# Three 256-column products per chunk become one of 512 columns and one of 256, their halves added on VectorE

**Trace summary.** The page is one execution under the profiler, slowest core; times in us unless marked ns, Lnnn a source line. Parts: engine busy times, 40 slices in busy tenths (PEclk is TensorE's granted clock), DMA queues, the critical chain, the costliest instruction groups (busy, mean ns, idle before and its releaser), DMA issues.

```text
span 3447.7 us, 39349 instructions
## 1 busy us (share of the span) xinstructions
PE 3045.8 (88%) x14780; PEld 2324.4 (67%) x14780; DVE 2475.6 (72%) x3458; ACT 1174.4 (34%) x1805; POOL 605.8 (18%) x692
## 2 busy tenths in 40 slices
PE   5899999999989998999799998799999997656665
PEld 1577887456768787659699898788888886222223
DVE  7888986556766765547664545588898997788886
ACT  1432323233233233133554635344444443111111
POOL 1000000000000000000000000022122213677773
PEclk9999999999989999999899999999999999788888
DMA  9554674434755676427444453499999999899996
GB/s 407 199 198 183 232 270 158 155 150 170 297 204 221 245 289 246 181 105 300 162 157 147 146 185 135 177 409 414 403 419 402 418 395 392 342 409 410 409 409 270
DMA packets 149479, 932.69 MB, mean 271 GB/s; under 512 B 21552, under 2 KB 30000, under 8 KB 40880
## 3 DMA queue, kind: packets, MB, share of 16 engines
q0 software_dynamic: 77568, 520.24, 38.5%
q1 hardware_dynamic: 57616, 384.82, 28.3%
q10 hardware_dynamic: 14112, 25.17, 1.9%
HBM read 900.79 MB, written 29.36 MB: 270 GB/s over the span
## 4 chain that ended last, share of the span: by engine, by line
PE 55%; DVE 15%; DMA 11%; PEld 7%; issue 5%; POOL 3%; ACT 2%; DVEq 0%; ACTq 0%; SPq 0%; PEldq 0%; POOLq 0%
PE psum L1060 22%; PE psum L1007 16%; PEld psum L1060 7%; PE psum L1067 6%; DMA memh<-dots,memr 4%; DVE w_lo L1317 4%; DMA memr<-in_panels_dram 3%; PE psum L1195 3%; DVE psum L2187 3%; DVE junk L1759 2%; PE psum L1212 2%; POOL memr L886 2%; POOL memh L874 2%; DMA memh<-in_panels_dram 1%; PE psum L1203 1%
## 5 line engine op out<-in xcount | busy, mean ns | idle before, releaser
L1317 DVE TENSOR_TENSOR w_lo<-memr,w_hi 128x1024 fp32r<-128x1024 f32 x614 | 737.4, 1221 | 395.7 <-ACT w_hi L1311 394.9
L1311 ACT ACTIVATE w_hi<-memr 128x1024 fp32r<-128x1024 f32 x614 | 640.9, 1056 | 972.2 <-PE psum L1060 388.1
L1060 PE MATMUL psum<-h_hi,w_hi 128*128 128x512 f32 (+1 forms) x1664 | 606.3, 364 | 43.9 <-DVE w_lo L1317 29.3
L1060 PE MATMUL psum<-h_hi,w_lo 128*128 128x512 f32 (+1 forms) x1664 | 580.9, 349 | 0.0
L1060 PE MATMUL psum<-h_lo,w_hi 128*128 128x512 f32 (+1 forms) x1664 | 580.4, 349 | 0.0
L1759 DVE CUSTOM_DVE_ANT_0 junk<-memr 128x2048 bf16<-128x2048 f32 x224 | 512.2, 2287 | 85.3 <-DMA memr<-in_ada_dram 64.7
L1234 PE MATMUL psum<-memr,memh 128*128 128x512 f32 x576 | 308.0, 693 | 200.8 <-ACT memh L1695 183.3
L1007 PE MATMUL psum<-w_hi,l_hi 128*128 128x512 f32 x1024 | 400.0, 391 | 14.5 <-DVE w_lo L1317 13.9
L1007 PE MATMUL psum<-w_hi,l_lo 128*128 128x512 f32 x1024 | 399.4, 390 | 0.0
L1007 PE MATMUL psum<-w_lo,l_hi 128*128 128x512 f32 x1024 | 399.3, 390 | 0.0
L1060 PEld LDWEIGHTS psum<-h_hi,w_hi 128*128 128x128 f32 x1664 | 322.1, 194 | 99.8 <-issue 40.2
(11 more groups left out here) (257 smaller groups left out, 4348.0 us busy)
## 6 DMA issues: line engine op xcount, KB each, us to landing
memr<-in_panels_dram SPq DMA_DIRECT2D x323, 1024.0 KB, 7.3
memr<-in_ada_dram POOLq DMA_DIRECT2D x168, 1024.0 KB, 6.0
memh<-in_panels_dram SPq DMA_DIRECT2D x16, 1024.0 KB, 24.0
dots<-sq ACTq DMA_DIRECT2D x64, 256.0 KB, 9.9
memh<-in_ada_dram POOLq DMA_DIRECT2D x8, 1024.0 KB, 16.2
memr<-in_xin_dram SPq DMA_DIRECT2D x1, 4096.0 KB, 41.6
gstore<-sq ACTq DMA_DIRECT2D x16, 256.0 KB, 2.7
memh<-gstore SPq DMA_DIRECT2D x2, 2048.0 KB, 7.3
```

What stands on the lines that cost most here:

```text
L1060: ins = pe.matmul(bank(o["bank"])[:, 0:o["w"]], w_[:, c, :], x_[:, kc, :], start=kc == 0 and j == 0, stop=kc == DC - 1 and j == 2)
L1311: act.activation(w_hi[:, m % HALVES, :, :], slot[:, 8 * i:8 * i + 8, :], ACT.Copy).then_inc(hi_ready, 1)
L1317: dve.tensor_tensor(w_lo[:, m % HALVES, :, :], raw_panel(o["g"])[0][:, 8 * i:8 * i + 8, :], w_hi[:, m % HALVES, :, :].bitcast(F32), ALU.su ...
```

**Timings so far.**

- median time: 3447.36 us
- time of the profiled execution: 3449.38 us
- its span: 3447.7 us
- PE, PEld busy: 3045.8 us (88%), 2324.4 us (67%)
- DVE, ACT, POOL busy: 2475.6 us (72%), 1174.4 us (34%), 605.8 us (18%)
- DMA moved: 932.69 MB, mean 271 GB/s

**Reference program.**

```python
def mixer_inputs(h, w_in, ...):                 # first block, twice
    p = h @ w_in
    q, k, v, g_gqa, cq, ckv, kr, g_mla = jnp.split(p, offsets, axis=-1)
...
    y = jnp.concatenate([o_gqa * jax.nn.silu(g_gqa), o_mla * jax.nn.silu(g_mla)], axis=-1)
    x = x + gate * (y @ w_out)                  # first block, twice
...
def _hybrid_mixer(h, w_in, ...):                # second block, once
    proj = h @ w_in                             # q, k, v, forget logits, lx, ly
    attn = _forgetting_attention(q, k, v, log_f)
    lru = _rg_lru(xc, ...) * jax.nn.gelu(ly)
    merged = jnp.concatenate([_rmsnorm(attn, g_attn_out), _rmsnorm(lru, g_lru_out)], axis=-1)
    return merged @ w_out
...
def _peer(h, w_q, k1, k2, u, vt):
    q = (h @ w_q).reshape(B, S, PEER_HEADS, 2, PEER_HALF)
```

**Patch.** For a narrow panel the hi and lo activations, which lie one behind the other, are read as one operand of 2 x 256 columns. A chunk is then one product of the hi weight with both (512 columns, a full bank) and one of the lo weight with the hi activation (256 columns, onto the first half of the bank). The two halves of the bank are added at the end by VectorE: with a `reduce_sum` over a strided view, or, where the output is added to the residual, with a second `scalar_tensor_tensor` behind the first. ScalarE no longer evicts these outputs; for the gates (`silu`) and `ly` (`gelu`) it works in place on what VectorE has joined. Wide panels are computed as before.

```diff
@@ names
-        h_hi, h_lo = split_view("h_hi", HL, DC, T2), split_view("h_lo", HL + HALF, DC, T2)
-        l_hi, l_lo = split_view("l_hi", HL, DC, S), split_view("l_lo", HL + DC * S, DC, S)
+        h_both, l_both = split_view("h_both", HL, 2, DC, T2), split_view("l_both", HL, 2, DC, S)
+        h_hi, h_lo = h_both[:, 0, :, :], h_both[:, 1, :, :]
+        l_hi, l_lo = l_both[:, 0, :, :], l_both[:, 1, :, :]
@@ outputs of the narrow panels (in_proj, in2, pqp)
-                o = dict(x=(h_hi[:, :, t0:T2], h_lo[:, :, t0:T2]), w=T2 - t0, eng="V" if t0 == 0 else "A", act=ACT.Copy)
+                o = dict(x=(h_hi[:, :, t0:T2], h_lo[:, :, t0:T2]), both=h_both[:, :, :, t0:T2], w=T2 - t0, eng="V", act=ACT.Copy)
...
-            return [dict(x=(l_hi, l_lo), w=S, eng="A", dst=dst, act=ACT.Gelu_apprx_tanh if kind == "ly" else ACT.Copy,
-                         kind=kind, i=i)]
+            o = dict(x=(l_hi, l_lo), both=l_both, w=S, eng="A" if kind == "ly" else "V", dst=dst, act=ACT.Gelu_apprx_tanh,
+                     kind=kind, i=i)
...
-            return [dict(x=(l_hi, l_lo), w=S, eng="A", act=ACT.Copy, dst=pq[:, p[2], :])]
+            return [dict(x=(l_hi, l_lo), both=l_both, w=S, eng="V", dst=pq[:, p[2], :])]
@@ TensorE (pe_pair and pe_output call it)
+        def pe_chunk(pe, o, kc, wh, wl):
+
+            first, last = kc == 0, kc == DC - 1
+            xh, xl = o["x"]
+            acc = bank(o["bank"])
+            if o["w"] == T2:
+                pe.matmul(acc, wh, xh[:, kc, :], start=first, stop=False)
+                pe.matmul(acc, wh, xl[:, kc, :], start=False, stop=False)
+                return pe.matmul(acc, wl, xh[:, kc, :], start=False, stop=last)
+            if first:
+                pe.matmul(acc, wh, o["both"][:, :, kc, :], start=True, stop=False, skip_group_check=True)
+            ins = pe.matmul(acc[:, 0:S], wl, xh[:, kc, :], start=False, stop=last, skip_group_check=True)
+            if not first:
+                ins = pe.matmul(acc, wh, o["both"][:, :, kc, :], start=False, stop=last, skip_group_check=True)
+            return ins
...
-                        for j, (w_, x_) in enumerate(((wh, xh), (wh, xl), (wl, xh))):
-                            ins = pe.matmul(bank(o["bank"])[:, 0:o["w"]], w_[:, c, :], x_[:, kc, :],
-                                            start=kc == 0 and j == 0, stop=kc == DC - 1 and j == 2)
+                        ins = pe_chunk(pe, o, kc, wh[:, c, :], wl[:, c, :])
@@ ScalarE in the mixer
             def evict(o):
-                if o.get("kind") in ("q", "k") and o["i"] >= 2:
-                    act.wait_ge(s_ready, mix["units"][2 * o["i"] - 3]["n"] + 1)
-                if o.get("kind") == "v" and o["i"] >= 2:
-                    act.wait_ge(v_turned, o["i"] - 1)
-                act.wait_ge(out_full, o["n"] + 1)
+                if o["eng"] != "A":
+                    return
...
-                    act.activation(o["dst"], b[:, 0:S], o["act"]).then_inc(evac["A"], 1)
+                    act.wait_ge(joined, o["joined"] + 1)
+                    act.activation(o["dst"], o["dst"], o["act"]).then_inc(evac["A"], 1)
@@ VectorE
+        def dve_join(dve, o):
+
+            b = bank(o["bank"])
+            dve.wait_ge(out_full, o["n"] + 1)
+            both = b.rearrange("p (a t) -> p t a", a=2)
+            if "gate" in o:
+                if gate_use[o["gate"]]:
+                    dve.wait_ge(g_out[gate_slot[o["gate"]]], 16 * gate_use[o["gate"]])
+                dve.reduce_sum(gate_st[:, gate_slot[o["gate"]], 0:S], both, AX_X).then_inc(joined, 1)
+            elif "joined" in o:
+                dve.reduce_sum(o["dst"], both, AX_X).then_inc(joined, 1)
+            else:
+                dve.reduce_sum(o["dst"], both, AX_X).then_inc(evac["V"], 1)
+
         def dve_gemm(dve, st, chain):
...
-                if o["eng"] == "V":
+                narrow = o.get("both") is not None and o["w"] == S
+                if narrow and "resid" not in o:
+                    dve_join(dve, o)
+                elif o["eng"] == "V":
                     dve.wait_ge(out_full, o["n"] + 1)
...
                         for x, (a0, a1), gate in o["resid"]:
                             ins = dve.scalar_tensor_tensor(x, b[:, a0:a1], gate, x, ALU.mult, ALU.add)
+                        if narrow:
+                            chain(ins)
+                            ins = dve.scalar_tensor_tensor(x, b[:, S:T2], gate, x, ALU.mult, ALU.add)
@@ VectorE in the mixer (dve_mix)
             def taken(o):
                 p_ = o["n"] - st["outs"][0]["n"]
+                if o.get("kind") in ("q", "k") and o["i"] >= 2:
+                    dve.wait_ge(s_ready, us[2 * o["i"] - 3]["n"] + 1)
+                if o.get("kind") == "v" and o["i"] >= 2:
+                    dve.wait_ge(v_turned, o["i"] - 1)
+                if "lru" not in o:
+                    dve_join(dve, o)
                 if unit_at(p_ - 2):
                     normalise(unit_at(p_ - 2))
                 if unit_at(p_ - 1):
```

More of the change, by code:

```diff
@@ L234, in build @@
         out_full = sem("out_full")
+        joined = sem("joined")
         evac = {"V": sem("evac_dve"), "A": sem("evac_act")}
@@ L284, in build @@
         stages = []
-        totals = dict(out=0, V=0, A=0, N=0, sq=0, ms=0, swap=0, unit=0, head=0, xn=0, ada=0, xh=0, xl=0, md=0, half=0, gate=0)
+        totals = dict(out=0, V=0, A=0, N=0, sq=0, ms=0, swap=0, unit=0, head=0, xn=0, ada=0, xh=0, xl=0, md=0, half=0, gate=0, joined=0)
         split_out = []
@@ L435, in in_proj @@
                            "g": (None, lo)}[kind]
-                o = dict(x=(h_hi[:, :, t0:T2], h_lo[:, :, t0:T2]), w=T2 - t0, eng="V" if t0 == 0 else "A", act=ACT.Copy)
+                o = dict(x=(h_hi[:, :, t0:T2], h_lo[:, :, t0:T2]), both=h_both[:, :, :, t0:T2], w=T2 - t0, eng="V", act=ACT.Copy)
                 if kind == "g":
                     o.update(store=gstore[:, i * T2 + t0:i * T2 + T2], eng="A", act=ACT.Silu)
+                    if t0:
+                        o["joined"] = totals["joined"]
+                        totals["joined"] += 1
                 else:
@@ L508, in out_proj @@
                 oc = out_chunk(p[2])
-                return [dict(x=(h_hi[:, :, lo:T2], h_lo[:, :, lo:T2]), w=T2 - lo,
+                return [dict(x=(h_hi[:, :, lo:T2], h_lo[:, :, lo:T2]), both=h_both[:, :, :, lo:T2], w=T2 - lo,
                              eng="V", part=oc // 8, squares=[X[:, oc, lo:T2]], resid=[(X[:, oc, a:b], (a - lo, b - lo), mod[:, ADA0[layer] + 2 * DC + oc, s:s + 1])
@@ L534, in build @@
         ga, lru_e, gb, lru_t = region(B, 8, S), region(B + 2048, 8, S), region(B + 4096, 8, S), region(B + 6144, 8, S)
-        m_hi, m_lo = split_view("m_hi", B, DC, S), split_view("m_lo", B + DC * S, DC, S)
+        m_both = split_view("m_both", B, 2, DC, S)
+        m_hi, m_lo = m_both[:, 0, :, :], m_both[:, 1, :, :]
         sq_flat = sq[:, :, :].rearrange("p a b -> p (a b)")
@@ L555, in in2 @@
                    "v": head[:, 2, :]}[kind]
-            return [dict(x=(l_hi, l_lo), w=S, eng="A", dst=dst, act=ACT.Gelu_apprx_tanh if kind == "ly" else ACT.Copy,
-                         kind=kind, i=i)]
+            o = dict(x=(l_hi, l_lo), both=l_both, w=S, eng="A" if kind == "ly" else "V", dst=dst, act=ACT.Gelu_apprx_tanh,
+                     kind=kind, i=i)
+            if kind == "ly":
+                o["joined"] = totals["joined"]
+                totals["joined"] += 1
+            return [o]
         mix = gemm(g, 42, in2)
@@ L583, in out2 @@
             oc = out_chunk(p[2])
-            return [dict(x=(m_hi, m_lo), w=S, eng="V", part=oc // 8, squares=[X2[:, oc, :]],
+            return [dict(x=(m_hi, m_lo), both=m_both, w=S, eng="V", part=oc // 8, squares=[X2[:, oc, :]],
                          resid=[(X2[:, oc, :], (0, S), mod[:, ADA0[2] + 2 * DC + oc, LAT:LAT + 1])])]
@@ L1027, in pe_pair @@
                         pe.wait_ge(xl_ready, chunks + kc + 1)
-                    wh, wl = w_hi[:, m % HALVES, c, :], w_lo[:, m % HALVES, c, :]
-                    xh, xl = o["x"]
-                    for j, (w_, x_) in enumerate(((wh, xh), (wh, xl), (wl, xh))):
-                        ins = pe.matmul(bank(o["bank"])[:, 0:o["w"]], w_, x_[:, kc, :],
-                                        start=kc == 0 and j == 0, stop=kc == DC - 1 and j == 2)
+                    ins = pe_chunk(pe, o, kc, w_hi[:, m % HALVES, c, :], w_lo[:, m % HALVES, c, :])
                     if c == TILES // 2 - 1:
@@ L1098, in score @@
                 q, k = qkv[:, h % 2, 0, :], qkv[:, h % 2, 1, :]
-                pe.wait_ge(evac["A"], st["outs"][place["k", h]]["ev"] + 1)
+                pe.wait_ge(evac["V"], st["outs"][place["k", h]]["ev"] + 1)
                 pe.wait_ge(f_cols_ready, h + 1)
@@ L1110, in turn_values @@
             def turn_values(h):
-                pe.wait_ge(evac["A"], st["outs"][place["v", h]]["ev"] + 1)
+                pe.wait_ge(evac["V"], st["outs"][place["v", h]]["ev"] + 1)
```

(16 more changed lines are left out.)

**Effect.** The kernel now needs 0.87% more time.

The changed kernel took 3477.11 us (median of 7 runs, 3470.19 to 3480.51) against 3446.99 us before (median of 8 runs): the ratio is 1.0087, 95% interval 1.0075 to 1.0098. It became slower by about 30 us. The profiled execution took 3473.67 us; it is one of the faster ones of its kernel, and the one before (3449.38 us) one of the slower, so the two traces differ by only 24.3 us.

A forecast was written before the change was run, and what follows sets the result against it. The prediction took TensorE to bound the kernel where the narrow products lie. Its terms, -20 (fusion), +21 (mixer pauses) and +6 (joins, gates, updates, clock), made +7, trimmed to +5 us: 3452 us, range 3431 to 3472.

The forecast's parts named there:

- Where TensorE stands, and how long: In the mixer, TensorE waits about 1.3 us for each of 16 units behind VectorE's join and normalising: 21 us lost.
- That the fusion's gain is only the start of one product: In narrow panels, a chunk goes from 358 to 344.5 ns; columns stay the same, only one start of 13.4 ns goes.
- About 20 us gained: Over 117 narrow panels x 16 chunks the saved starts give 25 us; with layer 1 counted half, about 20 us.
- half of layer 1: Layer 1, a third of the panels, counts half because TensorE already waited 39 us there for weights and activations.
- Joins at stage ends, the gates and the chained updates cost perhaps 4 us, the clock 2 us: Stage-end joins, layer 1's gates and two chained residual updates add perhaps 4 us; clock dips after new pauses 2 us.
- The 2 us taken off because ScalarE is relieved: Over the whole kernel, the sum of +7 us is trimmed to +5 since ScalarE is relieved.
- slower: Outcome for the whole kernel's time, given chance 0.41, against 0.34 for same and 0.25 for faster.

**Why the prediction was wrong, and what was right in it.**

**The main cause.** The kernel became 30 us slower because in the mixer of the second block VectorE now waits for the panel that TensorE is working on, and adds its halves, before it normalises the attention scores that TensorE transposes right behind that panel. TensorE stood 1.0 us for those scores before and 22.0 us after, 1.2 to 1.3 us for nearly each of 16 units. With the mixer alone put back to the old products and evictions the kernel took 3450.95 us, against 3477.11 us with the change and about 3446 us without it: 24 to 26 of the 30 us. With the join only moved behind the normalising and the maximum the changed kernel took 3459.23 us, and TensorE's wait for the scores fell to 6.1 us. And in the kernel before, VectorE's wait alone, with no join, cost 8.8 us.

**Where TensorE stands, and how long: right.** The forecast put the new order of VectorE's work (join, reciprocal, scaling, and only then the transposes) at 1.3 us for each of 16 units, 21 us. The trace has 22.0 us. The join was estimated from two smaller reductions at 0.69 us and takes 0.690 us. The small parts add up as well: without the join the pause is 0.6 us, with it 1.3 us.

**That the fusion's gain is only the start of one product: right in kind, wrong in size.** The mean durations (293 ns for 256 columns, 391 ns for 512) would have promised nearly 200 ns a chunk, more than 300 us in all; the distances between starts showed that nearly all of that is overlap. But the forecast took the distance of a 512-column product from a stage where all products have 512 columns and added that of one of 256 from a stage where all have 256 (225.2 + 119.3 ns as it read them, 226.7 + 120.0 ns from start to start). In alternation a 256-column product is followed after 117 ns and a 512-column one after 235 ns. The chunk went from 359.8 to 351.4 ns, 8.4 ns and not 13.4 ns, and over whole panels only 7 ns (5.76 to 5.65 us for 16). A gap in the operand is not why: with 512 adjoining columns the chunk still took 351.2 ns. What does slow the larger product in alternation stays open.

**"About 20 us gained": this is the step that failed most.** The forecast turned 13.4 ns a chunk into 25 us, and took off 5 us for half of layer 1. The 0.11 us that a panel saves make 13 us for 117 panels, and the time moved by less: with three products again and all joins kept, the kernel took 3483.02 us, so fusing was worth 6 to 8 us, nearly all of it in the mixer. In layer 1 it gave nothing. Its 16 gate panels show this: they took 113.1 us before and 112.1 us after, about 7 us a panel, though a panel's products alone need 5.76 and 5.65 us, with the DMA engines at 0.79 and 0.78 of their time. Half of layer 1 had been counted as lost; it was all of it. The forecast should have asked of every narrow stage, as it did of the mixer, what sets a panel's pace.

**"Joins at stage ends, the gates and the chained updates cost perhaps 4 us, the clock 2 us": too small, and no row stood behind either.** With layer 1 alone put back the kernel took 3466.01 us, 8 to 11 us less than with the change. In the traces layer 1's two projections took 466.6 to 475.3 us in the three kernels that have the old products there, and 477.7 to 484.3 us in the four that have the fused ones; with three products and the joins it was 479.2 us. So layer 1 lost about 11 us by the means, most of it with the joins alone. TensorE's idle time ahead of the narrow products grew with it (33.6 to 39.1 us without joins, 41.3 to 47.2 us with them), and what grew were the waits for the lower weights (24.5 us before, 29.8 us after), which VectorE makes in the same queue as the joins. That a join's wait for a full panel holds them up is argued from this; which join costs most was not tried. In the mixer the 33 short products of the `lru` outputs ran in 6.83 us at a granted clock of 1.00 before and in 9.86 us at 0.69 after, behind a pause of 2.7 us (1.5 before) for the convolution on VectorE. The 2 us taken off because ScalarE is relieved have no run behind them either: ScalarE's busy time fell by 16 us, and nothing shows that a stage was waiting for it.

**The sum.** Forecast: -20 for the fusion, +21 for the pauses, +6 for the rest, trimmed to +5, or 3452 us, range 3431 to 3472. Measured: about -6, +21 and some +15, together +30. Of the 23 us between +7 and +30 the fusion's gain is 14 and the rest 9. The 15 us is a remainder of the other numbers. Most of it has a place: 8 to 11 us in layer 1, 3.0 us in the slower `lru` products and 2.3 us at the mixer's end. The sign was right, and "slower" was the likeliest outcome in the forecast (0.41), but a change that was called nearly neutral cost 0.9%.

**What to carry to other kernels.**

Price a fused or split matmul by the distance between starts in a stretch where TensorE never stands, and in the very alternation that the change will have; mean durations of pipelined matmuls say nothing of it. When a result moves to another engine, look first at what that engine does next for the critical one: an in-order queue turns a harmless copy into a wait for everything behind it, and here that cost about three times what the fusion gave. Where it must move, put it behind the work that somebody waits for (that alone brought back 17.9 of 30 us), and look at what else the queue still holds ahead of that work.

**What the runs showed of the hardware.**

- At full clock, starts lay 120.0 ns apart for 256 columns and 226.7 ns for 512 (fp32r operands, a weight load ahead of each product), both 13 ns above the time of the columns at 2.4 GHz, 106.7 and 213.3 ns. The Trainium skill, TensorE: Matmul & The Clock Gate, section "Back-to-back issue gap", gives the columns at 2.4 GHz plus 2.5 ns for what it calls the isolated gap, and about 131 ns at 512 columns for a sustained stream of weight loads and matmuls. Neither is what these traces have.
- With 512 and 256 columns in alternation, 235 ns and 117 ns followed, 4.7 ns more for the pair than the two streams by themselves (351.4 ns against 226.7 + 120.0 = 346.7 ns), whether the 512 columns adjoined or lay in two pieces.
- The granted clock at the 33 short products of the `lru` outputs did not fall for the pause ahead of them alone. With the fused products, four traces have a pause of 2.7 us there and then a granted clock of 0.69 to 0.82 over those products, 8.3 to 9.9 us for them. With three products and the joins kept, TensorE waited 2.7 us too, and they took 6.83 us at 1.00. The stretch after it (length, PE, PEld, DVE, ACT, POOL, PEclk, DMA, GB/s) had a granted clock of 0.98 in that run:

```profile
1744.62:1994.78 250.16, 223.62 (x1707) 210.69 (x1705) 138.56 (x223) 106.96 (x161) 0.00 (x0) 0.98 0.38 137
```

- Sixteen pauses of 1.3 us in 243 us left the granted clock nearly whole: 0.99 after, 1.00 before.
